# Hybrid pooling and sliding-window attention layer: attention on unfolded 192-key rows instead of folded 128-key rows

**Profile.** One profiled execution on the slowest core, in us unless ns is written; L12 is line 12 of the kernel. 1 busy time (PEld: TensorE's weight loads), 2 busy tenths in 40 slices (PEclk: granted clock), 3 DMA queues, 4 the chain that ended last, 5 costly groups with the idle time before them and its releaser, 6 DMA issues. The chain is left out here.

```text
span 119.5 us, 1796 instructions; the slowest of 8 cores (115.5 to 119.5 us)
## 1 busy us (share of the span) xinstructions
PE 100.1 (84%) x633; PEld 91.2 (76%) x633; DVE 92.9 (78%) x146; ACT 60.9 (51%) x127; POOL 61.1 (51%) x56
## 2 busy tenths in 40 slices
PE   4966999999999949974999199976997899999800
PEld 3555699999999939964999099966985688889800
DVE  0506579107989999999999999699999998909791
ACT  4315595339993947694818761911938444000010
POOL 3020000613799997599699915694787640003150
PEclk9998559999999999997699959999999999999995
DMA  3999999793145566495532040004404578000044
GB/s 92 255 283 312 342 336 321 221 274 139 43 171 196 178 247 213 95 391 233 174 95 88 0 176 0 0 5 170 184 0 176 176 182 344 5 0 0 11 165 176
DMA packets 6228, 19.32 MB, mean 162 GB/s; under 512 B 675, under 2 KB 1740, under 8 KB 6092
## 3 DMA queue, kind: packets, MB, share of 16 engines
q1 hardware_dynamic: 6220, 19.21, 48.9%
HBM read 18.15 MB, written 1.06 MB: 161 GB/s over the span
## 5 line engine op out<-in xcount | busy, mean ns | idle before, releaser
L431 PE MATMUL acc<-x_lo,w_hi 128*128 128x256 f32 (+5 forms) x136 | 40.7, 302 | 0.3 <-DVE w_lo L765 0.3
L431 PE MATMUL acc<-x_hi,w_hi 128*128 128x256 f32 (+5 forms) x136 | 39.2, 307 | 1.8 <-ACT w_hi L606 1.8
L431 PE MATMUL acc<-x_hi,w_lo 128*128 128x256 f32 (+5 forms) x136 | 40.4, 300 | 0.0
L1034 POOL TENSOR_TENSOR w_lo<-w_stage,w_hi 128x1024 fp32r<-128x1024 f32 x10 | 25.1, 2512 | 21.6 <-ACT w_hi L606 21.5
L431 PEld LDWEIGHTS acc<-x_hi,w_hi 128*128 128x128 f32 x136 | 27.3, 204 | 3.9 <-ACT w_hi L606 2.5
L431 PEld LDWEIGHTS acc<-x_lo,w_hi 128*128 128x128 f32 x136 | 28.0, 206 | 0.6 <-DVE w_lo L765 0.6
L431 PEld LDWEIGHTS acc<-x_hi,w_lo 128*128 128x128 f32 x136 | 27.8, 205 | 0.0
L606 ACT ACTIVATE w_hi<-w_stage 128x1024 fp32r<-128x1024 f32 x22 | 22.9, 1053 | 3.3 <-DMA w_stage<-weights 1.9
L770 DVE TENSOR_TENSOR w_lo<-w_stage,w_hi 128x1024 fp32r<-128x1024 f32 x12 | 17.0, 1434 | 0.6 <-ACT w_hi L606 0.5
L551 PE MATMUL acc<-w_hi,mix_hi 128*128 128x512 f32 (+1 forms) x32 | 11.9, 370 | 1.0 <-POOL mix_lo L1093 0.9
L553 PE MATMUL acc<-w_hi,mix_lo 128*128 128x512 f32 (+1 forms) x32 | 11.7, 366 | 0.0
(11 more groups left out here) (115 smaller groups left out, 206.8 us busy)
## 6 DMA issues: line engine op xcount, KB each, us to landing
w_stage<-weights SPq DMA_DIRECT2D x22, 512.0 KB, 4.3
head_stage<-head SPq DMA_DIRECT2D x7, 448.0 KB, 9.6
head_stage<-x_rows SPq DMA_DIRECT2D x1, 1024.0 KB, 8.3
head_stage<-ln_g SPq DMA_DIRECT2D x1, 512.0 KB, 6.5
head_stage<-ln_b SPq DMA_DIRECT2D x1, 512.0 KB, 7.3
out<-head_stage SPq DMA_DIRECT2D x1, 512.0 KB, 2.7
table_sb<-table SPq DMA_DIRECT2D x1, 390.5 KB, 8.1
bias<-scratch SPq DMA_DIRECT2D x2, 192.0 KB, 4.3
```

What stands on the lines that cost most here:

```text
L431: return mm(to, w[:, i % RING, k * P:(k + 1) * P], x[:, k, first:], start=start, stop=stop)
L1034: tt_(out=w_lo[:, i % RING, :], in0=w_stage[:, (i - HT) % STAGES, :], in1=w_hi[:, i % RING, :].bitcast(F32), op=ALU.subtract).then_inc(w_s ...
```

**Old kernel.**

- time, median of 3 (lowest to highest): 122.21 us (121.89 to 125.86)
- profiled execution: span of the slowest core: 119.5 us
- spans of the 8 cores: 115.5 to 119.5 us
- TensorE busy: 100.1 us (84%)
- VectorE busy: 92.9 us (78%)
- ScalarE busy: 60.9 us (51%)
- GpSimd busy: 61.1 us (51%)
- TensorE, last idle ahead of the output projection's end: 0.95 us at 92.9 us

**Task.**

```python
def sliding_window_gqa(q, k, v, sinks, rel_bias):     # 8 query heads, 2 key heads, 64 channels
    ...
    scores = jnp.einsum('bnqhgd,bnkhd->bnhgqk', qb, kb) * (HEAD_DIM ** -0.5)
    dist = qi + BLOCK - kj                              # BLOCK = WINDOW = 128
    valid = (dist >= 0) & (dist < WINDOW) & (key_abs >= 0)
    scores = jnp.where(valid, scores + bias, NEG_INF)
    probs = jax.nn.softmax(jnp.concatenate([scores, sink], axis=-1), axis=-1)[..., :-1]
    out = jnp.einsum('bnhgqk,bnkhd->bnqhgd', probs, vb)
    ...
def hybrid_layer(x, ...):
    h = x @ w_in
    u_pool, g_pool, q, k, v, g_attn = jnp.split(h, IN_SPLITS, axis=-1)
    y_pool = multiscale_pool(u_pool, pool_w, pool_scale) * jax.nn.silu(g_pool)
    y_attn = sliding_window_gqa(q, k, v, sinks, rel_bias) * jax.nn.silu(g_attn)
    y = jnp.concatenate([y_pool, y_attn], axis=-1) @ w_out
    return layer_norm(DEEPNORM_ALPHA * x + y, ln_g, ln_b)
```

**Change tried.** The fold goes away. The scores of a row keep their 192 columns (and the sink) through maximum, exponential and normalisation. The normalised rows are written into a buffer padded with zeros, in which 256 columns cover two whole key blocks, and that buffer is transposed: 8 transpositions a unit instead of 4, into two PSUM banks. The product with v then has two key blocks of 128 rows with 512 columns each, for high and low part: 4 products a unit instead of 6 of 256 columns. The scores are made by two accumulating products of 192 columns (k's high and low part) instead of one of 384 columns whose halves VectorE adds; for the first block a third product with one row of ones adds the halo mask. The order lists lose the dropped steps and are otherwise the same.

```diff
 scores_of(n, t), for a in range(2):
-    to = s_ps[:, a, 0:2 * SPAN].rearrange("p (l k) -> p l k", l=2)
-    last = mm(to, q, k2[:, g, :, query:query + SPAN], start=True, stop=True)
+    to = s_ps[:, a * SPAN:(a + 1) * SPAN]
+    mm(to, q, k2[:, g, 0, query:query + SPAN], start=True, stop=False)
+    last = mm(to, q, k2[:, g, 1, query:query + SPAN], start=False, stop=(b > 0))
+    if b == 0:
+        outside = bias_hi[0:1, C_HALO + query:C_HALO + query + SPAN]
+        last = mm(to, bias_hi[0:1, C_ONES:C_ONES + P], outside, start=False, stop=True)
 transpose(n):
-    for h in range(GQ):
-        last = nc.tensor.transpose(t_ps[:, h, :], probs[:, h, 0:P], ident)
+    for e in range(2):
+        for m in range(GQ):
+            last = nc.tensor.transpose(t_ps[:, e, m * P:(m + 1) * P], probs[:, m // 2, (2 * (m % 2) + e) * P:(2 * (m % 2) + e + 1) * P], ident)
 weigh(n):
-    pe.wait_ge(band_hi_ready, n + 1)
-    pe.wait_ge(band_lo_ready, n + 1)
-    pe.wait_ge(rest_ready, 2 * (n + 1))
-    for a in range(2):
-        ...
-        mm(half(v_ps), v2[:, run + 1, g, :], half(band_hi), start=True, stop=False)
-        mm(half(v_ps), v2[:, run + 1, g, :], half(band_lo), start=False, stop=False)
-        last = mm(half(v_ps), v_rest[:, run, g, :], half(rest), start=False, stop=True)
+    pe.wait_ge(t_low, n + 1)
+    to = v_ps[:, :, :].rearrange("p m q -> p (m q)")
+    for e in range(2):
+        mm(to, v2[:, b + e, g, :], pt_hi[:, e, :], start=(e == 0), stop=False)
+        last = mm(to, v2[:, b + e, g, :], pt_lo[:, e, :], start=False, stop=(e == 1))
 ScalarE
-            def double(): ...                      # copies of v for the folded keys
-                    last = nc.scalar.activation(probs[:, h, :], scores[:, g, h, SUB:], ACT.Exp,
+                    last = nc.scalar.activation(expd[:, h, :], scores[:, g, h, :], ACT.Exp,
 VectorE
-                stt(out=scores[:, g, 2 * t:2 * t + 2, 0:SPAN], in0=s_ps[:, :, SPAN:2 * SPAN], scalar=SCALE,
-                    in1=pair_bias, op0=ALU.mult, op1=ALU.add).then_inc(low_biased, 1)
-            def biased_scores(n, t): ...           # adds the half of k's high part
-            def merge(n): ...                      # fold, and halo mask
-            def rest_of(n, pt, rows): ...          # masked copies, twice a unit
+                stt(out=scores[:, g, 2 * t:2 * t + 2, 0:SPAN], in0=s_ps[:, 0:2 * SPAN].rearrange("p (a k) -> p a k", a=2),
+                    scalar=SCALE, in1=pair_bias, op0=ALU.mult, op1=ALU.add).then_inc(biased, 1)
-                nc.vector.tensor_reduce(out=neg_max[:, :], in_=scores[:, g, :, SUB:], op=ALU.max, axis=AX.X,
+                nc.vector.tensor_reduce(out=neg_max[:, :], in_=scores[:, g, :, :], op=ALU.max, axis=AX.X,
-                tt_(out=probs[:, :, 0:P], in0=probs[:, :, 0:P],
-                    in1=inv_total[:, :].unsqueeze(2).broadcast_to([P, GQ, P]), op=ALU.mult).then_inc(probs_ready, 1)
+                tt_(out=probs[:, :, :].rearrange("p t (a k) -> p t a k", a=2)[:, :, :, 0:SPAN], in0=pair(expd[:, :, 0:SPAN]),
+                    in1=pair(inv_total[:, :].unsqueeze(2).broadcast_to([P, GQ, SPAN])), op=ALU.mult).then_inc(probs_ready, 1)
 GpSimd
+            nc.gpsimd.memset(probs[:, :, :], 0.0)
-            def banded(n, pt, band, given, made): ...   # masked copies, twice a unit
```

More of the change, by code:

```diff
@@ L26 @@
 BLOCKS = T // P
-VB = XT // (P // 2) - 1
+KB = 1 + BLOCKS
 KT = D // P
@@ L100 @@
     split.9 split.10 exp.0 split.11 take.a1 take.q2 split.12 high.0 take.q3 split.13 split.14
-    exp.1 take.u2 double maps pooled.3 high.1 split.15 split.16 take.u1 copy.0 exp.2 pooled.2
+    exp.1 take.u2 maps pooled.3 high.1 split.15 split.16 take.u1 copy.0 exp.2 pooled.2
     take.a2 split.17 tail split.18 take.a3 high.2 take.u0 split.19 take.p3 mix.0 copy.1 exp.3
@@ L106 @@
 VECTOR_ORDER = jobs("""
[L107 to L113, removed]
+    split.4 take.k take.q0 take.q1 constants  scores.0.0 values  scores.0.1 take.a0
+     max.0 split.9 split.10  total.0 scores.1.0 norm.0 take.q2  pooled.3
+    scores.1.1 take.a1  low.0 max.1 take.q3   total.1  norm.1
+    scores.2.0 split.14  scores.2.1 low.1  pooled.2 max.2  maps
+    total.2  norm.2 scores.3.0 take.a2 sum.0  gate.0 scores.3.1 pooled.1
+    split.18 max.3 take.a3 take.p3 low.2 gated.3  total.3 pooled.0 norm.3 sum.1
+     take.p2 gate.1 gated.2 low.3   take.p1 sum.2 gated.1
     split.19 take.p0 gate.2 gated.0 split.20 split.21 tail sum.3 gate.3 split.22 split.23
@@ L117 @@
 GPSIMD_ORDER = jobs("""
[L118 to L121, removed]
+    split.5 split.6 split.7 split.8 window.3 split.11 split.12  split.13
+    window.2 split.15   pooled.3 window.1 split.16 pooled.2 window.0
+     mix.0  gated.3 split.17 pooled.1  gated.2 pooled.0
+     mix.1 gated.1 mix.2 gated.0 mix.3
 """)
@@ L140, in window_count @@
     return sum(WINDOW_STEPS[o] + 1 for o in POOL_ORDER[:pool_rank(g)]) + k
-C_SINKS, C_SCALE, C_MASK, C_FIRST = 0, HEADS, HEADS + GROUPS, HEADS + GROUPS + 1
+C_SINKS, C_SCALE, C_FIRST = 0, HEADS, HEADS + GROUPS
 C_IDENT = C_FIRST + GROUPS * HALO
 C_POOL = C_IDENT + P
-C_REST = C_POOL + GROUPS * P
-TABLE = C_REST + SUB
+TABLE = C_POOL + GROUPS * P
+C_ONES = HEADS + ROW
+C_HALO = C_ONES + P
+CONSTS = C_HALO + 2 * P
 def hybrid_layer(nc, head, weights, x_rows, table, bias_consts, ln_g, ln_b,
@@ L180, in hybrid_layer @@
         half_scale = sb("half_scale", [P, GROUPS])
-        bias_parts = sb("bias_parts", [BUCKETS + 1, HEADS + ROW])
-        bias_hi = sb("bias_hi", [BUCKETS + 1, HEADS + ROW], F32R)
+        bias_parts = sb("bias_parts", [BUCKETS + 1, CONSTS])
+        bias_hi = sb("bias_hi", [BUCKETS + 1, CONSTS], F32R)
         bias_lo = sb("bias_lo", [BUCKETS + 1, HEADS], F32R)
@@ L193, in hybrid_layer @@
         v_t = sb("v_t", [P, XT])
-        v2 = sb("v2", [P, VB, KV, P], F32R)
-        v_rest = sb("v_rest", [P, VB - 1, KV, P], F32R)
+        v2 = sb("v2", [P, KB, KV, P], F32R)
         tanh_t = sb("tanh_t", [P, 2, T])
@@ L209, in hybrid_layer @@
         scores = sb("scores", [P, KV, GQ, SPAN + 1])
[L210 to L216, removed]
+        expd = sb("expd", [P, GQ, SPAN + 1])
+        probs = sb("probs", [P, 2, 2 * (2 * P + SUB)])
+        pt_hi = sb("pt_hi", [P, 2, GQ * P], F32R)
+        pt_lo = sb("pt_lo", [P, 2, GQ * P], F32R)
         av_low = sb("av_low", [HD, GQ, P])
@@ L232, in hybrid_layer @@
         acc = [ctx.enter_context(nc.psum_tensor(f"acc{i}", [P, HALF], F32)) for i in range(4)]
-        s_ps = ctx.enter_context(nc.psum_tensor("s_ps", [P, 2, HALF], F32))
-        t_ps = ctx.enter_context(nc.psum_tensor("t_ps", [P, GQ, P], F32))
+        s_ps = ctx.enter_context(nc.psum_tensor("s_ps", [P, HALF], F32))
+        t_ps = ctx.enter_context(nc.psum_tensor("t_ps", [P, 2, GQ * P], F32))
         v_ps = ctx.enter_context(nc.psum_tensor("v_ps", [P, GQ, P], F32))
@@ L282, in hybrid_layer @@
         v_low = sem("v_low")
-        v_doubled = sem("v_doubled")
         window_step = sem("window_step")
@@ L293, in hybrid_layer @@
         scores_ready = sem("scores_ready")
-        low_biased = sem("low_biased")
         biased = sem("biased")
-        merged = sem("merged")
         max_ready = sem("max_ready")
@@ L303, in hybrid_layer @@
         t_low = sem("t_low")
-        band_hi_ready = sem("band_hi_ready")
-        band_lo_ready = sem("band_lo_ready")
-        rest_ready = sem("rest_ready")
         av_ready = sem("av_ready")
@@ L332, in low_sem, with value_blocks @@
             return w_split_dve, len([j for j in range(HT, i + 1) if j not in POOL_LOW])
[L334 to L339, removed]
+        def value_blocks():
+            return t_ps[:, 0, 0:KB * P].rearrange("p (b g d) -> p b g d", b=KB, g=KV)
         def tile_cols(name):
@@ L352, in out_bank @@
         def out_bank(n, b, col):
-            return s_ps[:, 0, :] if col else bank(ITEMS[2 * n + b - 4])[:, :]
+            return s_ps[:, :] if col else bank(ITEMS[2 * n + b - 4])[:, :]
         @block.sync
@@ L414, in _ @@
             for _ in range(WARM_UP):
-                mm(t_ps[:, :, :], k2[:, 0, 0, 0:P], q2[:, 0, :, :, :].rearrange("p n h q -> p (n h q)"),
+                mm(t_ps[:, 0, :], k2[:, 0, 0, 0:P], q2[:, 0, :, :, :].rearrange("p n h q -> p (n h q)"),
                    start=True, stop=True)
@@ L420, in bias_rows @@
                 pe.wait_ge(consts_split, 1)
-                to = s_ps[0:HEADS, 0, 0:ROW]
-                mm(to, bias_hi[:, 0:HEADS], bias_hi[:, HEADS:], start=True, stop=False)
-                mm(to, bias_lo[:, :], bias_hi[:, HEADS:], start=False, stop=True).then_inc(row_ready, 1)
+                to = s_ps[0:HEADS, 0:ROW]
+                mm(to, bias_hi[:, 0:HEADS], bias_hi[:, HEADS:C_ONES], start=True, stop=False)
+                mm(to, bias_lo[:, :], bias_hi[:, HEADS:C_ONES], start=False, stop=True).then_inc(row_ready, 1)
             def flat(ps):
@@ L483, in values @@
                 pe.wait_ge(vu_copied, VU_TILES.index("v") + 1)
-                for b in range(1 + BLOCKS):
```

(102 more changed lines are left out.)

**After the run.** Slower: a run takes 3.1% more time than it did.

The unfolded kernel took 125.93 us (median of 5 runs, 125.39 to 126.21) against 122.36 us for the kernel before (5 runs). The ratio is 1.0311, with a 95% interval of 1.0263 to 1.0359: slower by 3%, where 119.2 us had been forecast.

What follows compares the result with a forecast made beforehand. VectorE was taken to bound the kernel between 35 and 93 us, TensorE after that. Waits of -7 us plus 4.2 us of added TensorE work gave about -3 us, so 119.2 us, range 116.5 to 126.5 us.

Steps and rivals of the forecast that it cites:

- the engine that never rests: VectorE between 35 and 93 us: 9.90 and 9.79 us busy of 10, TensorE idle 1.5 to 2.5 us in such a stretch.
- these to shrink to about 1 us: TensorE's four waits for the normalised rows before the transposition: 8.0 us in total to about 1 us, -7 us.
- VectorE was to lose 10 us of work: VectorE: some 18 us taken away, part given back by wider normalisation, maximum and low part; net about -10 us.
- gets about as much work as it loses: ScalarE's work over the kernel: claimed to stay about equal, with no size given.
- the forecast's sum: Whole kernel: -7 us of TensorE's waits plus 4.2 us of its added work, about -3 us.
- TensorE's added work: TensorE: further transpositions +1.7 us, products with v +0.9 us and score products +1.6 us, together +4.2 us.
- the 16 further transpositions: TensorE's transpositions of the normalised rows: 16 more at about 0.105 us each, +1.7 us.
- the products with v: TensorE: 16 products of 512 columns at 0.23 us for 24 of 256 at 0.12 us, +0.9 us.
- the 32 score products of 192 columns: TensorE's scores: part of 40 products at about 0.11 us replacing 16 of about 0.17 us, +1.6 us for all 40.
- The 8 products of one row: Halo mask on TensorE: counted among the 40 score products at about 0.11 us each.
- The forecast's way to a slower kernel: TensorE's 192-column score products at about 0.32 us: 40 cost 12.8 us, time 126.5 us; slower by over 2%: chance 0.37.
- The normalisation of 768 columns: VectorE's normalisation, 768 columns instead of 512: from 8.1 us to about 12 us.

**Why the prediction was wrong, point by point.**

The forecast was 119.2 us, 3 us faster; measured were 125.93 us against 122.36 us.

**The main cause is a new wait for a buffer, which the forecast didn't count.** The product with v now reads the transposed probabilities directly, where it used to read masked copies of them. So ScalarE's copy of the next unit waits for TensorE's product of the last unit, which TensorE's list has behind the next unit's transposition and up to a whole projection tile. The trace shows 17.6 us of this wait in three places. With a second set of the two buffers (and the gates moved in memory to make room), all else as changed, the kernel took 115.82 us, 10 us less than the 125.93 us, and 5% less than the kernel before. The same wait put alone into the old kernel brought that from 121.80 to 125.51 us; about 3 us of this are the wait, as TensorE's time from the first score product to the output projection went from 58.1 to 61.1 us (median of the eight cores).

Of the 6.7 us between forecast and result, the waits that didn't go are 4.8 us (7 us less forecast, 2.2 us measured), and TensorE's work is another 2.6 us (6.8 instead of 4.2 us); together they overshoot by 0.7 us. The second was needed too for a slower kernel: with the eight products for the halo mask left out and the buffer wait left in, it took 121.15 us.

**The forecast read VectorE as the engine that never rests, with TensorE idle behind it: right in the main.** VectorE had 8.9 us of work in the 10 us from 75 us, 9.7 to 9.9 in the other stretches from 35 us, and TensorE's 8.0 us of waits for the normalised rows were VectorE's doing. The unfolded kernel has TensorE busy without a gap from 24 to 65 us (before, gaps of 1.2 and 2.5 us stood there), and with two sets of buffers this wait was 0.6 us in all, where about 1 us had been forecast.

**"That is more than the 8.0 us of waits, so I expect these to shrink to about 1 us": this is the step that failed.** TensorE's waits of 8.0 us for the normalised rows were to fall to 1 us, as VectorE was to lose 10 us of work. VectorE lost 12.5 us, and the waits only fell to 5.8 us. The forecast took it that no other engine would step in; of ScalarE it said that it gets about as much work as it loses, which its sum bears out (60.9 and 60.4 us) but not its order. But the masked copies were also a second set of buffers. Without them ScalarE stood up to 7.8 us at a time with everything behind it in its list: the low part, the maximum and exponential of the next unit and the tanh of the gates came late, and TensorE again waited 5.8 us for normalised rows. The Trainium skill ("Perfetto Trace Analysis", section "Tensor Engine Instruction (MATMUL, LD_WEIGHTS)") calls ScalarE's and VectorE's queues strict first-in, first-out. The trace agrees: ScalarE ran nothing in the 7.80 us ahead of the copy at 78.24 us.

**The clock was left out of the sum.** TensorE on the slowest core, from the first score product to the first product of the output projection, in the kernel before, the kernel after and the one with two sets of buffers (from and to; length; PE busy us and products; clock; DMA share; GB/s):

```profile
30.87:89.00 58.13, 49.69 (x373) 0.94 0.40 137
...
31.24:93.65 62.41, 55.90 (x405) 0.95 0.36 127
...
30.55:83.46 52.91, 52.31 (x405) 1.00 0.46 154
```

TensorE is idle 8.4, 6.5 and 0.6 us. In each of the first two it had a granted clock of 0.50, the 1.2 GHz level, for 6.8 us, behind idle gaps; half of what it worked at that clock is 3.3 and 3.1 us, an estimate of what this cost. With two sets it had 1.00 throughout. So the low clock doesn't explain why the kernel after is slower, but it does explain a good part of what two sets gave: against the kernel before, 7.8 us less idle time, 3.3 us less for the clock and some 6 us more products are about -5 us in this stretch. Another 1.3 us came off the output projection (24.1 to 22.9 us), where a wait of 0.9 us for GpSimd's low part was gone. Measured were -6.0 us, where the forecast's sum, which left the clock out, had -3.

**TensorE's added work was put at 4.2 us: mis-sized, it was about 6.8 us.** By starts in the trace, the 16 further transpositions cost 1.8 us (forecast 1.7), the products with v 1.0 us (0.9), and the 32 score products of 192 columns 0.6 us over the 16 of before. The 8 products of one row that add the halo mask were taken at 0.11 us each, 0.9 us, and cost 3.4 us, because each stands between products of 128 rows. Left out of the kernel with two sets of buffers they gave 3.0 us (115.82 to 112.79 us).

**The forecast's way to a slower kernel was that products of 192 columns are paced three times slower, at about 0.32 us: they aren't.** It gave 126.5 us (its own terms add up to 126.8), near the measured time, but for a reason that the trace refutes: the products of 192 columns followed each other at 0.11 us. What was slow was the product with few rows. This was the only way to a slower kernel that the forecast named, and the upper end of its range, 126.5 us, is the time that it gave. That the measured time lies inside the range is luck.

The normalisation of 768 columns was put at 12 us and took 7.1 us, less than the 8.1 us for 512 columns before. The forecast scaled a mean by the width, but the four single durations are 0.95, 0.96, 2.60 and 2.62 us (before: 1.02, 1.99, 2.20 and 2.85 us). In both kernels the long ones are those during which GpSimd was subtracting a tile of weights (`w_lo`), and the short ones are not; this is read off the traces and wasn't tried.

**What to carry to other kernels.**

A copy that looks like mere overhead may also be what frees a buffer early: before taking it out, look at who reads the buffer now, where that reader stands in its engine's list, and what stands behind the writer in its own. Give such a buffer a second set in the same change, and look for the room in memory whose first use is over. Keep small side products on TensorE in the same number of rows as their neighbours (a third product of 128 rows took 0.12 us here where one of 1 or 33 rows added 0.42; a mask padded to 128 rows wasn't run); and count an idle gap of TensorE together with the lower clock that follows it.

**What the runs showed of the hardware.**

- A product of 1 row or of 33 rows between products of 128 rows held up its successor by 0.28 to 0.29 us and started 0.20 us after its predecessor; a third product of 128 rows and 192 columns took its place at 0.12 us. The number of rows (1 or 33) made no difference. Two products of 33 rows and 384 columns behind each other were 0.17 us apart, like two of 128 rows, with 0.27 us at the change on either side: it is the change that costs. The Trainium skill ("TensorEngine Tiling (Array Packing)", section "Key Properties") says that a change of the tiling mode drains TensorE; the trace fits this, but what mode each product ran in isn't among its rows.
- Products of 192 and transpositions of 128 columns both keep a pace of about 0.11 us, close to the 0.12 us of 256 columns: below 256 columns little was won.
- After a gap of 4.3 us on TensorE the granted clock was 0.50 for 6.8 us on three cores and 3.4 us on the other five, although TensorE was busy all the time; on the slowest core of the kernel before each of two gaps of 2.5 us was followed by 3.4 us at 0.50. With one gap of 0.6 us left it stayed at 1.00 from 30 to 90 us on all eight cores.
- VectorE's normalisation of 128x768 took 0.95 to 0.96 us or 2.60 to 2.62 us in one kernel, the longer both times that GpSimd's subtraction of a 128x1024 tile of weights ran beside it.
